# Seven buffers for the convolution's copies in the first unit, and stores and fetches on other queues

**Trace summary.** How to read it: one execution, slowest core, us unless ns; L and a number is a source line. 1 busy time by engine, 2 the same in 40 slices (tenths; PEclk the granted TensorE clock), 3 DMA queues, 4 the chain that set the end, 5 groups by cost and what they waited for, 6 DMA issues and landing times.

```text
span 800.4 us, 14356 instructions; the slowest of 8 cores (791.0 to 800.4 us)
## 1 busy us (share of the span) xinstructions
PE 749.7 (94%) x4674; PEld 397.0 (50%) x4674; DVE 477.5 (60%) x802; ACT 297.4 (37%) x512; POOL 192.5 (24%) x287
## 2 busy tenths in 40 slices
PE   8869869889999988999999997999999999999994
PEld 7546546555444433445555564666544444444441
DVE  0212437785566644779465664578766555589767
ACT  1113236763322233663122232677311114564230
POOL 5232104111223321111232320231122232110091
PEclk9999989999999999999999999999999999999998
DMA  8797849979699896455499999798467778440052
GB/s 125 129 176 175 161 87 156 154 152 208 182 208 227 206 202 124 85 75 75 67 219 203 222 214 147 107 180 179 71 159 180 185 202 195 80 80 14 1 184 106
DMA packets 86296, 118.05 MB, mean 147 GB/s; under 512 B 31984, under 2 KB 53840, under 8 KB 85712
## 3 DMA queue, kind: packets, MB, share of 16 engines
q0 software_dynamic: 30848, 65.68, 45.7%
q1 hardware_dynamic: 55376, 51.45, 26.0%
HBM read 132.11 MB, written 23.17 MB: 194 GB/s over the span
## 4 chain that ended last, share of the span: by engine, by line
PE 67%; DMA 17%; issue 5%; DVE 4%; SPq 3%; ACT 3%; POOL 1%; DVEq 0%; ACTq 0%; POOLq 0%
PE ps L538 43%; PE ps L610 19%; DMA ustream<-ub 5%; DMA cb<-cbt 4%; DMA ucq<-ustream 3%; PE ps L555 3%; DMA w4s<-w 2%; SPq L1317 2%; DMA wrg<-w_in_r 2%; PE ps L574 1%; DVE xT L839 1%; SPq L1332 1%; PE ps L570 1%; ACT L646 1%; DVE Xn L842 1%
## 5 line engine op out<-in xcount | busy, mean ns | idle before, releaser
L538 PE MATMUL ps<-xT,wrg 128*128 128x512 bf16 (+6 forms) x2880 | 533.2, 342 | 11.9 <-ACT cbt L646 6.1
L538 PEld LDWEIGHTS ps<-xT,wrg 128*128 128x128 bf16 x2880 | 280.6, 99 | 248.5 <-issue 28.8
L610 PE MATMUL ps<-wo,yb 128*128 128x512 bf16 x768 | 178.5, 379 | 0.0
L1175 POOL DMA_DIRECT2D wrg<-w_in_r x136 | 74.5, 556 | 344.9 <-PE ps L538 337.6
L610 PEld LDWEIGHTS ps<-wo,yb 128*128 128x128 bf16 x768 | 75.1, 98 | 86.0 <-issue 0.2
L839 DVE SCALAR_TENSOR_TENSOR Rb<-Rb,ps 128x512 f32<-128x512 f32 (+1 forms) x59 | 40.2, 681 | 68.6 <-PE ps L610 64.2
L646 ACT ACTIVATE sgc<-ps 128x384 f32<-128x384 f32 (+3 forms) x40 | 20.8, 519 | 123.1 <-PE ps L538 120.1
L839 DVE SCALAR_TENSOR_TENSOR Rb<-Rb,mv,lnbc_s 128x1024 f32<-128x1024 f32 x48 | 61.4, 1280 | 8.5 <-POOL mv L1187 8.0
L839 DVE SCALAR_TENSOR_TENSOR sgc<-uac,par,sgc 128x384 f32<-128x384 f32 (+3 forms) x80 | 51.8, 647 | 24.2 <-ACT sgc L646 20.0
L839 DVE SCALAR_TENSOR_TENSOR ub<-sgc,ps 128x384 bf16<-128x384 f32 (+3 forms) x40 | 23.5, 589 | 62.1 <-ACT sgc L646 53.7
L646 ACT ACTIVATE cbt<-ps,par 128x512 bf16<-128x512 f32 (+2 forms) x40 | 23.9, 604 | 89.4 <-PE ps L555 67.9
(11 more groups left out here) (88 smaller groups left out, 526.7 us busy)
## 6 DMA issues: line engine op xcount, KB each, us to landing
wrg<-w_in_r POOLq DMA_DIRECT2D x136, 256.0 KB, 6.5
ucq<-ustream SPq DMA_DIRECT2D x96, 131.0 KB, 3.8
Rb<-xin SPq DMA_DIRECT2D x16, 512.0 KB, 6.7
x1s<-Rb POOLq DMA_DIRECT2D x16, 512.0 KB, 6.3
Rb<-x1s SPq DMA_DIRECT2D x13, 512.0 KB, 6.6
wo<-w_out_r POOLq DMA_DIRECT2D x24, 256.0 KB, 11.2
ucq<-ustream SPq DMA_DIRECT2D x32, 135.0 KB, 5.5
out<-Rb POOLq DMA_DIRECT2D x8, 512.0 KB, 5.3
```

What stands on the lines that cost most here:

```text
L538: o = mm(p[:, 0:n], lhsT=wrg[:, k % NSLOT, kk, :], rhs=xT(kk, tok, n), start=(kk == 0), stop=(kk == 7))
L610: o = mm(po[0:n, :], lhsT=yb[:, ec, off:off + n], rhs=wo[:, ec, 512 * h:512 * h + 512], start=(idx == 0), stop=(idx == 11))
L1175: pool.h.dma_start(out=wrg[:, k % NSLOT].rearrange("p k c -> p (k c)"), in_=src).then_inc(d_w[k % NSLOT], 16)
```

**Starting point.**

| what | us |
|---|---|
| time, median of 3 runs | 806.13 (805.53 to 809.06) |
| the profiled execution's own time | 801.94 |
| its span on the slowest core (1) | 800.4 |
| TensorE busy over the span | 749.7 |
| TensorE idle ahead of the convolution's matmuls, over the span, ended by `ucq` | 16.0 |
| TensorE idle ahead of the sums, over the span, ended by `cb` | 5.3 |
| TensorE idle ahead of the sums of squares, over the span, ended by `sqb` | 2.4 |
| TensorE busy in 50 to 100, 100 to 150, 275 to 335, 465 to 510 | 40.38, 41.30, 53.75, 39.87 |
| granted clock in the same four stretches | 0.93, 0.93, 1.00, 0.92 |
| share of the DMA engines' time in the same four stretches | 0.85, 0.80, 0.67, 0.82 |

**Task.**

```python
h = einsum("btd,de->bte", x, w_in)                  # 4608 columns
...
u_b = b_v * sigmoid(b_g)                            # gated stream, 512 channels
u_b = causal_depthwise_conv(u_b, conv_b_w, conv_b_b)  # 31 taps along time
u_b = silu(layer_norm(u_b, ln_b_g, ln_b_b))         # over the 512 channels
y_b = u_b * silu(b_z)
...
out = einsum("bte,ed->btd", concatenate([y_a, y_b, y_c]), w_out)
x = layer_norm(ALPHA * x + out, ln_g, ln_b)
```

**Patch.**

- In unit 0 the copies have seven homes: the three of before, and four in the tensor `Rb`. A half waits for the one that had its home before, so only h = 7 waits in unit 0 (for h = 0); later units use three homes as before. The first fetches into `Rb` now wait for the last convolution of unit 0.
- The gated stream is stored by ScalarE's queue, 1.5 us behind the group in the plan, and no longer by GpSimd's (1.4 us). The fetch is planned 5.0 us behind the group instead of 3.6, and the convolution 12.5 us instead of 10 after the expected end of the fetches.
- `cbt` has four buffers instead of three (the index `m % 3` becomes `m % NCB` wherever it is used).
- The sums are planned 8.5 us behind the last convolution instead of 6.0, and the squares ahead of them 5.6 us earlier than the sums instead of 4.0.
- The twelve loads of `wo` (256 KB each) go one with each of the twelve A groups, and no longer two with each of the last six. The 1 MB load of `lnbc` moves from 55 us of the plan to 138 us. The folds of the pooling weights are spread otherwise over the A and C groups.

```diff
@@ -56,6 +56,11 @@
     return max(i for i, (a, _) in enumerate(XT_TILES) if a <= tok)
+
+
+U_HOME = [3, 4, 5, 6, 0, 1, 2, 3] + [i % 3 for i in range(24)]
+U_PREV = [max([i for i in range(h) if U_HOME[i] == U_HOME[h]], default=None) for h in range(32)]
+U_USE = [U_HOME[:h].count(U_HOME[h]) + 1 for h in range(32)]
@@ -146,6 +151,8 @@
 FIN = 25
+NCB = 4
+LAG = 12.5
 END = 30
@@ -202,8 +209,8 @@
             due = P.col
-            if h >= 3:
-                due = P.cv_end[h - 3] + int(12.0 * US) if h - 3 in P.cv_end else P.col + US
+            if U_PREV[h] is not None:
+                due = P.cv_end[U_PREV[h]] + int(12.0 * US) if U_PREV[h] in P.cv_end else P.col + US
             if h and h - 1 not in P.cv_end:
@@ -215,7 +222,7 @@
                 for t in range(len(UNIT_TILES[u])):
-                    P.wait_for(it.end + int((6.0 + 16.0 * t) * US), lambda t=t: stats1(u, t))
+                    P.wait_for(it.end + int((8.5 + 16.0 * t) * US), lambda t=t: stats1(u, t))
         return go
@@ -245,7 +252,7 @@
                 P.u_free = max(b.end + int(4.2 * US), P.u_free) + int(3.0 * US)
-                P.wait_for(P.u_free + int(10.0 * US), conv(u, g, r))
+                P.wait_for(P.u_free + int(LAG * US), conv(u, g, r))
@@ -256,14 +263,14 @@
         group("Ab", u, g, t, int(2.4 * US))
-        if u % 2 == 0 and g == 3:
-            fold(u, t)
+        if u % 2 == 0 and g == 3 and t != 1:
+            fold(u, t // 2)
     def C_step(u, i, t):
         group("Cu", u, i, t, int(1.8 * US))
         group("Cz", u, i, t, int(1.6 * US))
-        if u % 2 == 0 and (i, t) == (1, 0):
-            fold(u, 3)
+        if u % 2 == 0 and t == 1 and i < 2:
+            fold(u, 2 + i)
@@ -351,7 +358,7 @@
         ub = sb("ub", [128, 3, 512], BF16)
-        cbt = sb("cbt", [128, 3, 512], BF16)
+        cbt = sb("cbt", [128, NCB, 512], BF16)
         uac = sb("uac", [128, 2, 1088], F32)
@@ -362,16 +369,18 @@
...
+        spare = Rb[:].rearrange("p a d -> p (a d)")
         U = [bank_u[:, 1080 * i:1080 * i + 1080].bitcast(BF16) for i in range(3)]
+        U += [spare[:, 1080 * i:1080 * i + 1080].bitcast(BF16) for i in range(4)]
...
@@ -544,9 +553,9 @@
                 pe.wait_ge(sem["diag"], q + 1)
-                pe.wait_ge(d_u[h % 3], 64 * (h // 3 + 1))
+                pe.wait_ge(d_u[U_HOME[h]], 64 * U_USE[h])
                 w = pairs(u) + 12
-                uv = U[h % 3][:, 0:4 * w].rearrange("p (s c) -> p s c", s=4)
+                uv = U[U_HOME[h]][:, 0:4 * w].rearrange("p (s c) -> p s c", s=4)
                 tl = PIECES[u][p]
@@ -649,12 +658,13 @@
                 stages.append((end("Bz", k), 0, "szs", k))
+                stages.append((end("Bg", k) + us(1.5), 0, "us", k))
             for k in tiles["cv"]:
                 stages.append((end("cv", k), 0, "cbe", k))
...
                 u, t = k
                 e1, e2 = end("s1", k), end("s2", k)
-                stages.append((P.at["s1", k].start - us(4.0), 1, "squ", k + (0,)))
+                stages.append((P.at["s1", k].start - us(5.6), 1, "squ", k + (0,)))
                 stages.append((e1, 1, "stat", k))
@@ -694,6 +704,12 @@
                     run(sgc[:, m % 2, 0:n], ps[P.at["Bg", k].bank][:, 0:n], AF.Tanh, "gate", scale=0.5)
+                elif stage == "us":
+                    u, g, t = k
+                    tok, n, _ = reach(u, t, 32)
+                    m = num["Bg", k]
+                    act.wait_ge(sem["glu"], m)
+                    act.h.dma_start(out=ud_d[u // 2, g, :, :, tok // 2:(tok + n) // 2], in_=ub[:, m % 3, 0:n].rearrange("p (o b) -> p o b", o=2)).then_inc(d_us[m % 3], 16)
                 elif stage == "szs":
...
@@ -1213,12 +1229,9 @@
             for u in (0, 2):
-                spots = [k for k in tiles["Av"] if k[0] == u and k[1] >= 2]
+                spots = [k for k in tiles["Av"] if k[0] == u]
                 for j, k in enumerate(spots):
-                    stages.append((P.at["Av", k].start, 2, "wo", (u // 2, 2 * j)))
-                    stages.append((P.at["Av", k].start, 3, "wo", (u // 2, 2 * j + 1)))
-            for k in tiles["Bg"]:
-                stages.append((end("Bg", k) + us(1.4), 0, "us", k))
+                    stages.append((P.at["Av", k].start, 2, "wo", (u // 2, j)))
             stages.append((us(55), 1, "pw", 0))
@@ -1233,12 +1246,6 @@
                     load_weight(pool, k)
-                elif stage == "us":
-                    u, g, t = k
-                    tok, n, _ = reach(u, t, 32)
-                    m = num["Bg", k]
-                    pool.wait_ge(sem["glu"], m)
-                    g_.dma_start(out=ud_d[u // 2, g, :, :, tok // 2:(tok + n) // 2], in_=ub[:, m % 3, 0:n].rearrange("p (o b) -> p o b", o=2)).then_inc(d_us[m % 3], 16)
                 elif stage == "pow":
@@ -1272,9 +1279,9 @@
                         h = u_half(u, g, r)
-                        at = end("Bg", last(u, g)) + us(3.6 + 0.1 * r)
-                        if h >= 3:
-                            at = max(at, P.cv_end[h - 3] + us(0.9))
+                        at = end("Bg", last(u, g)) + us(5.0 + 0.1 * r)
+                        if U_PREV[h] is not None:
+                            at = max(at, P.cv_end[U_PREV[h]] + us(0.9))
                         stages.append((at, 0, "ud", (u, g, r)))
@@ -1295,7 +1302,8 @@
                 stages.append((end("p2", (s, 1)) + us(9.5 if s < END else 5.5), 2, "out", s))
-            stages.append((us(55), 1, "late", 0))
+            stages.append((us(50), 1, "late", 0))
+            stages.append((us(138), 1, "lnbc", 0))
             stages.append((P.at["Cu", (2, 0, 0)].start, 1, "lnbc", 1))
@@ -1303,8 +1311,8 @@
                     b0 = (UNIT_TILES[u][0][0] - 30) // 2
-                    if h >= 3:
-                        sp.wait_ge(sem["cv"], cv_last[h - 3])
+                    if U_PREV[h] is not None:
+                        sp.wait_ge(sem["cv"], cv_last[U_PREV[h]])
                     if u > 0 and 2 * g + r < 3:
@@ -1314,7 +1322,7 @@
                         src = bass.AP(src.tensor, src.offset, [[TOK // 2, 32], [1, 4], [1, w]])
-                        d.dma_start(out=U[h % 3][:, s4 * w:s4 * w + w], in_=src).then_inc(d_u[h % 3], 16)
+                        d.dma_start(out=U[U_HOME[h]][:, s4 * w:s4 * w + w], in_=src).then_inc(d_u[U_HOME[h]], 16)
                 elif stage == "wf":
...
@@ -1371,11 +1381,11 @@
                 elif stage == "late":
-                    d.dma_start(out=lnbc[:].rearrange("p a d -> p (a d)"), in_=lnbc_d[0]).then_inc(sem["d_lnbc"], 16)
                     d.dma_start(out=par[:, 1].rearrange("p g c -> p (g c)"), in_=par_d[1]).then_inc(sem["d_parb"], 16)
                 elif stage == "lnbc":
-                    sp.wait_ge(sem["shf"], 16)
-                    d.dma_start(out=lnbc[:].rearrange("p a d -> p (a d)"), in_=lnbc_d[1]).then_inc(sem["d_lnbc"], 16)
+                    if k:
+                        sp.wait_ge(sem["shf"], 16)
+                    d.dma_start(out=lnbc[:].rearrange("p a d -> p (a d)"), in_=lnbc_d[k]).then_inc(sem["d_lnbc"], 16)
                 elif stage == "out":
```

More of the change, by code:

```diff
@@ L368, in build_nc @@
         sC = [bank_u[:, 2080 + 256 * i:2336 + 256 * i].bitcast(BF16) for i in range(3)]
-        names = ("gate glu tailb szs cbe squ stat sdv lnv rec xsub xmul xsil yB diag "
-                 "va am ataps ca saz ab yA cua scz scan dpl qpp yC taila tailc ini_ "
+        names = ("gate glu szs cbe squ stat lnv xsub xmul xsil yB diag "
+                 "va am ataps ca saz ab yA cua scz scan dpl yC taila tailc ini_ "
                  "half sdl lnl fo fld k kb r0 r1 bn agg sd rcp sca shf p2c "
[2 rows of a table removed]
+                 "hr hq h1 h2 h3 hsd hc "
+                 "Bv Bg Bz Av Ac Az Ab Cu Cz cv s1 s2 p2 hm warm eps_ "
                  "uah cuh fix ka kc nmr fin pg pb rcv h4 ones_ d_out "
@@ L384, in build_nc @@
         d_x = ring("d_x", 8)
-        d_u = ring("d_u", 3)
-        d_cb = ring("d_cb", 3)
+        d_u = ring("d_u", 7)
+        d_cb = ring("d_cb", NCB)
         d_us = ring("d_us", 3)
@@ L450, in build_nc @@
         cv_last, d_cb_at = {}, {}
-        landed = [0, 0, 0]
+        landed = [0] * NCB
         for k in tiles["cv"]:
@@ L455, in build_nc @@
             cv_last[u_half(u, g, r)] = m
-            landed[m % 3] += 16 * len(PIECES[u][p])
-            d_cb_at[m] = landed[m % 3]
+            landed[m % NCB] += 16 * len(PIECES[u][p])
+            d_cb_at[m] = landed[m % NCB]
         def rb_slot(s):
@@ L493, in cb_ready @@
                 m = num["cv", (u, g, r, p)]
-                eng.wait_ge(d_cb[m % 3], d_cb_at[m])
+                eng.wait_ge(d_cb[m % NCB], d_cb_at[m])
         def tensor_program(pe):
@@ L709, in scalar_program @@
                     act.wait_ge(sem["d_par"] if u < 2 else sem["d_parb"], 16)
-                    if m > 3:
-                        act.wait_ge(d_cb[m % 3], d_cb_at[m - 3])
+                    if m > NCB:
```

(7 more changed lines are left out.)

**Predicted.** TensorE was taken to bound the kernel, busy for 749.7 of 800.4 us. Gains of 12 (first-unit waits), 3 (clock) and 5 (units 1 to 3), less 2, made 18 us: 788 us predicted, range 777 to 801.

**After the run.** Change in run time: +0.78%.

The changed kernel takes 811.33 us (median), the kernel before 806.12 us in the same rounds; the ratio is 1.0078, with a 95% interval from 1.0052 to 1.0104. It is slower by 0.8%, where a gain of 2% was forecast. Some executions of any of these kernels run longer than the rest, most of them with a lower clock on one die; they are left out of every ratio here, as are cores 6 and 7 of one profile further down, while the medians still hold them.

The account below looks back on a forecast made before the run.

Parts of the forecast that it names:

- Twelve us of waits saved in the first unit, and 3 us of clock: First 200 us of TensorE: 12 of 15.7 us of waits removed, and about 3 of 6 us lost to clock back.
- the waits named: TensorE, first 200 us: waits of 6.31 and 3.3 us for copies and 6.14 us behind `cb`; about 4, 3.3 and 4.5 saved.
- The 3 us of clock: Granted clock 0.93 in 50 to 100 and 100 to 150 us, some 3 us lost in each; about 3 of 6 back.
- A quicker store of the gated stream on ScalarE's queue: Convolution's copies, first unit: store on another queue, with 2.5 us more matmuls ahead, takes about 4 us off the 6.31 us wait.
- Five us in units 1 to 3 from the store and the later sums: Units 1 to 3: of 6.4 us waits for copies and up to 5.3 for `cb`, about 5 us saved.
- Two us set against it for `wo` and ScalarE: A 2 us loss: ScalarE's 40 stores each wait for VectorE's gated tile; `wo` loads meet the convolution's fetches.
- The way to the other side, ScalarE held behind VectorE at 40 stores, 24 us: ScalarE releases TensorE's banks late, some 0.6 us per store: 24 us lost against 18 gained; slower by over 0.5%: 0.06.
- The ending on the slower side: Whole kernel slower by over 0.5%, chance 0.06; about 812 us if ScalarE stands behind VectorE at each store.

**Why the prediction was wrong.**

The forecast was a gain of 18 us; the changed kernel lost 0.8%. (A core's work is four units, 0 to 3, two layers of two blocks of tokens; unit 0 is the first, and the groups B, A and C are the columns of the three mixers.) The main cause of the loss is the earlier place of the twelve loads of `wo`, the output projection's weights. That no gain stood against it has a second cause, the first step below: the waits of the first unit moved instead of going. With the `wo` loads put back alone in the changed kernel (all these runs with plain instead of transposing transfers into `xT`), the ratio to the kernel before went from 0.9964 to 0.9819; with the loads moved alone in the kernel before, it went from 0.9817 to 1.0031. In both directions two stages moved and hardly another: unit 0 (by 4.8 and 6.0 us) and the A and C groups of unit 2 (by 10.8 and 10.3 us). The loads make small transfers behind them late. In the changed kernel's profile the last six transfers of the third unit that bring the convolution's results to `cb`, 32 or 48 KB each, took 17.6 us (median) to land, with six 256 KB loads of `wo` issued within the 19 us before them; TensorE needs them for the layer norm's sums and waited 13.8 us. With plain transfers into `xT` they took 12.1 us with the loads ahead of them and 4.4 with the loads behind the sums. In the changed kernel itself the loss in the rest of unit 2 is 6.1 us, not 10; the likely reason is that the kernel before already lost several us there, since that stage took 106.2 us with its transposing transfers and 99.2 with plain ones.

The steps of the forecast, one by one:

- *Twelve us of waits saved in the first unit, and 3 us of clock.* On the profiled core the waits named did go: the first convolution starts without one, and so does the one that waited 3.2 us, which the forecast put down to the three homes of the copies. But unit 0 took 191.5 us as against 191.6. The work ran into the next wait on the same path, 12.08 us in which ScalarE could not empty the convolution's fifth result because its four buffers (`cbt`) had not been carried to `cb`; the waits for copies and behind `cbt` in the first 200 us add up to 12.8 us (median of the cores) before and after. This is the step that failed first: a wait that a DMA ends was counted as removed, although the transfers all stayed and the DMA share there was already 0.85. The seven homes also let eight fetches of copies stand ahead of the transfers to `cb` in SyncE's queue. Putting the old order of the two back there took the wait behind `cbt` off all eight cores and brought 7.0 to 13.8 us of waits for copies (over the span) instead, with unit 0 only 2.7 us shorter and no gain in the time. The 3 us of clock did not come in sum either: on the profiled cores the granted clock went from 0.93 to 0.86 in 50 to 100 us and from 0.93 to 1.00 in 100 to 150. With `wo` out of the way the homes and the rest are worth about 3 us in unit 0 (186.0 against 189.1 us, plain transfers), not 15.
- *A quicker store of the gated stream on ScalarE's queue.* It was only a little quicker: the median time to landing of the 96 KB stores went from 6.7 to 5.6 us and of the 128 KB ones from 4.8 to 4.5, and the one that held up the fetches of the third channel group took 10.08. The Trainium skill ("DMA: Bandwidth & Descriptors", section "Issuing engines are not separate DMA queues") says that transfers of all issuing engines run on the same 16 DMA engines, and that issuing from several engines at once saves only the time that the issue takes; these landing times, 1.1 and 0.3 us shorter, agree with that in the main.
- *Five us in units 1 to 3 from the store and the later sums.* In the A and C groups of unit 1 this came, 4.9 us, of which the projection ahead of them took back 1.9. In unit 2 the `wo` loads turned it into a loss of 6.1. In unit 3 the later sums themselves cost: VectorE's second layer norm came among mixer C's scans, and the tile of `yb` that the last projection needs next was ready only at 758.9 us, 4.7 us after that projection began (core 4). The last projection took 45.7 us (median of the cores) instead of 41.6. With the fourth unit's sums planned 6.0 us behind its last convolution again instead of 8.5, and nothing else put back (plain transfers), it took 41.6 us on all eight cores. This term had the wrong sign in the last unit.
- *Two us set against it for `wo` and ScalarE.* This term was mis-sized, and looked only at the first unit: with plain transfers `wo` cost 5 to 6 us there and about 10 in the third unit, where the same line of the plan moves the second layer's loads and where the forecast did not look.
- *The way to the other side, ScalarE held behind VectorE at 40 stores, 24 us.* No loss of that size came: the changed kernel with `wo` put back keeps all 40 stores on ScalarE and stands at 0.9819, where the kernel before without them stands at 0.9817. The ending on the slower side was forecast at about 812 us, near the 811.33 measured, but with the wrong mechanism; the nearness is luck.

What stays open: how the loss of 0.8% splits between `wo` and the later sums with the transposing transfers in place, since the runs had plain ones. The stages are the same ones, and there the changed kernel is 1.5% over the kernel before (0.9964 against 0.9817). The seven homes, ScalarE's stores and the fourth buffer of `cbt` were not tried one by one, and the three parts that were put back singly (the `wo` loads, the fourth unit's sums, the order in SyncE's queue) were not put back together. The 1.9 us in the projection among the B groups of unit 1 go with a wait of VectorE for the residual, 4.6 to 10.5 us on all eight cores and none before, behind the 1 MB load of `lnbc` that the change moved there; no run put that load back alone.

**What to carry to other kernels.**

Where transfers set the waits, a load that nobody waits for is not free: ask which small transfers are issued just behind it and who waits for those, in every stage that the same line of the plan reaches, not only in the one that the change is meant for. A wait that a transfer ends is saved only as far as the transfer ends sooner; freeing a buffer for it lets it start sooner and moves the queue to the next consumer, here the buffers behind the convolution. An in-order queue that issues both fetches for the next step and the results of this one has to be read line by line when the condition that kept them apart is removed.

**What the runs showed that was not expected.**

The transposing transfers into `xT`, twenty of them and only 16 of 256 KB, were worth more than the whole change: the kernel before with plain transfers of the same bytes took 0.9817 of its own time (0.9742 to 0.9893), about 15 us less. The stages that got shorter most are the rest of unit 1 (99.5 to 92.8 us) and of unit 2 (106.2 to 99.2), the waits at the sums and the last convolutions among them, and on the profiled cores the DMA share in 465 to 500 us went from 0.91 to 0.76. Plain transfers do not do the transposition, so this is a price and not a proposal.
